# Split pieces of the expert passes in four buffers in place of six, and a seventeenth half slot in the weight ring

## Chip, cores and metric

The kernel runs on one core of one Trainium2 chip. The metric is the device time of one execution, in microseconds (us). The time before is the median of 3 runs.

## What is computed

Two layers of a streaming encoder on 256 tokens of width 1024, in float32. Layer 0 is differential attention and a dense SwiGLU; layer 1 is gated linear attention and a SwiGLU over 8 experts, of which every token uses two. Nearly all weights are the experts'. The part that the change touches, cut from the reference:

```
def swiglu(x, w1, w3, w2):
    return (jax.nn.silu(x @ w1) * (x @ w3)) @ w2

def moe_swiglu(h, router_w, w1, w3, w2):
    logits = (xf @ router_w).astype(jnp.float32)
    top_val, top_idx = lax.top_k(logits, TOP_K)
    gates = jax.nn.softmax(top_val, axis=-1)
    ...
    y = lax.map(expert_block, (buf_tok.reshape(n_blocks, EXPERT_BLOCK), block_exp))
    y = y.reshape(P, D) * buf_g[:, None].astype(y.dtype)
    out = jax.ops.segment_sum(y, buf_tok, num_segments=N + 1)[:N]
```

With D = 1024 and a hidden width of 3584, one expert has 44 MB of weights, all eight 352 MB.

## The kernel before, in words

Attention, the dense SwiGLU and the gated linear attention fill the first 528 us of the span. Then come the **expert passes**, one for each expert. An expert's weights are cut into 21 slots of 2 MB (`stream_of_expert`, by chunks of 1024, 1024, 1024 and 512 hidden columns: w1, w3, then w2), each slot into 4 pieces of 1024 columns and each piece into 2 **parts** of 128x512. SP streams the weights from HBM in half slots of 1 MB, in the order in which they are used. Half n goes to place n modulo the length of `HOMES`: 12 places are the ring's six slots, and 4 lie in tiles beside it (`beside_x`, `beside_out`, `beside_w`, `beside_lo`), 16 in all. From the 17th half on, SP waits until the half that lay there has been used (`wait_left`, L781 and L786). The first halves that go beside the ring wait until what lay in that memory is dead (`wait_vacated`).

The order of the passes is fixed by `KINDS` and `run_of_passes`: A, B, A, A, B, C (its first 12 slots), B, C (the rest), B. I call these passes 0 to 7, with pass 5 in two pieces, 5a and 5b, around pass 6. The experts are given to the passes by their number of tokens.

- **Kind A** (passes 0, 2, 3) has up to 128 tokens. Its product needs more than one rounded matmul: each part of the weights is split into a high and a low piece. ACT copies the raw part, rounded, to `hi_piece` (L2183), DVE subtracts it from the raw part to `lo_piece` (L2977), and PE then does three matmuls of 512 columns with them (L1658, L1659, L1660).
- **Kind C** (pass 5) does the same for 128 tokens, and has 32 more, for which PE reads the raw weights with unsplit matmuls (L1575, L1589).
- **Kind B** (passes 1, 4, 6, 7) has up to 64 tokens and reads the raw weights alone (L1731, L1743). ACT and DVE do almost nothing in it.

`DEPTH` = 6 parts have a buffer each for their pieces, in pairs: `hi_first`, `hi_second`, `hi_third`, and the same for `lo`. Semaphores hold the three engines together: ACT's copy of part Q waits for `w_free`, which PE raises after the third matmul of part Q - `DEPTH`; DVE waits for `hi_done`; PE waits for `lo_done`. The same `lo_done` lets SP refill the half slot.

Each engine runs its instructions in the order written. In `expert`, at each piece q, ACT and DVE first split up to `EAHEAD` = `DEPTH` - 1 parts beyond q's first part (`split_to`), and then do what is due at q:

- the **silu** (L2276, ACT) of a chunk, at the first piece of its w3, after PE has finished w1
- the **product** with w3's result (L3105, DVE), at the last piece of w3. It waits for `w_free` of that piece
- the **turn**: two pieces later (four in the first chunk) PE transposes the hidden values (L1676), ACT copies them (L2288) and DVE takes their low part (L3113)
- at a pass's start the output of the pass before: raw (L3025 or L3012, DVE), high (L2238 or L2234, ACT), low (L3036, DVE), and from the eighth piece on four additions to the result (L3052, DVE), one a piece
- in pass 0 the gates (L2887 to L2891), the places of the experts and of the tokens (`places`, L2912 to L2922, and L2932 to L2938), in passes 0, 2, 3 and 5 a dispatch of tokens (L2865, DVE), and near the end of a pass the next tokens gathered (PE L1490, ACT L2221 and L2223, DVE L2998 to L3003)
- at the start of pass 3 eight registers are loaded by ACT (L2359, L2360), four each by PE and DVE.

The wait that holds `split_to` back, in the code of ACT:

```
act.wait_ge(w_free, PIECES + max(Q - DEPTH + 1, FQ))
A(hi_piece(Q), raw_piece(SPLITS[r], q, j), ACT.Copy).then_inc(hi_done, 1)
```

Of the kernel before, what the change touches and what calls it, by code (L numbers as in the profile page):

```python
# [13 lines left out]
ACT = mybir.ActivationFunctionType  # L14
AX_X = mybir.AxisListType.X
F32 = mybir.dt.float32
F32R = mybir.dt.float32r
I32 = mybir.dt.int32

P = 128  # L20
# [28 lines left out]
SUB = 1024  # L49
# [3 lines left out]
AHEAD = PIECES - 1  # L53
PART = 512
PIECE_PARTS = SUB // PART
DEPTH = 6
EAHEAD = DEPTH - 1

BASE = "ABAABCBB"
# [68 lines left out]
def build(nc, t):  # L128
# [50 lines left out]
    GQ = 4 * len(gkeys)  # L179
# [1 line left out]
    BY_TOKENS = (2, 3)  # L181
    GSLOTS = 3
    HALVES = 2 * SLOTS
    BESIDE = ("x", "out", "w", "lo")
    HOMES = list(range(8)) + [HALVES + i for i in range(len(BESIDE) - 1)] + list(range(8, HALVES + 1))
    HOMES[-1] = HALVES + BESIDE.index("lo")


    proj_rank = {k: i + 1 for i, k in enumerate([k for k in order if k[0][:-1] in ("in", "out")])}
# [8 lines left out]
    with ExitStack() as ctx:  # L198
        def sb(name, shape, dt=F32):
            return ctx.enter_context(nc.sbuf_tensor(name, shape, dt))  # L200

        def sem(name):
            return ctx.enter_context(nc.semaphore(name))
# [16 lines left out]
            w_hi = of_splits.enter_context(nc.sbuf_tensor("w_hi", [P, PIECES, SUB], F32R))  # L220
            w_lo = of_splits.enter_context(nc.sbuf_tensor("w_lo", [P, PIECES, SUB], F32R))
        hi_first = sb("hi_first", [P, 2, PART], F32R)
        hi_third = sb("hi_third", [P, 2, PART], F32R)
        lo_third = sb("lo_third", [P, 2, PART], F32R)
        hi_second = sb("hi_second", [P, 2, PART], F32R)
        beside_w = sb("beside_w", [P, 2 * SUB])
        lo_first = sb("lo_first", [P, 2, PART], F32R)
        lo_second = sb("lo_second", [P, 2, PART], F32R)
        beside_lo = sb("beside_lo", [P, 2 * SUB])
# [4 lines left out]
        beside_x = sb("beside_x", [P, 2 * SUB])  # L234
# [17 lines left out]
        beside_out = sb("beside_out", [P, 2 * SUB])  # L252
# [25 lines left out]
        rt = sb("rt", [P, 9, TT * NE])  # L278
# [27 lines left out]
        landed_second = [sem(f"landed_second{i}") for i in range(SLOTS)]  # L306
        landed_beside = [sem(f"landed_beside{i}") for i in range(len(BESIDE))]
        s_ada = sem("s_ada")
# [69 lines left out]
        g_free = sem("g_free")  # L378
# [9 lines left out]
        s_lge = sem("s_lge")  # L388
# [8 lines left out]
        s_g2e = sem("s_g2e")  # L397
        s_y = sem("s_y")
        s_lgm = sem("s_lgm")
        s_rexp = sem("s_rexp")  # L400
        hi_done = sem("hi_done")
        lo_done = sem("lo_done")
        slot_left = sem("slot_left")
# [90 lines left out]
        xc = work[:, 1, 1536:1792].rearrange("p (k n) -> p k n", k=KT)  # L494
        y_rawx = work[:, 1, 512:1024]
        hid_1 = [w[:, :, :, :].rearrange("p c b n -> p c (b n)") for w in (hid_hi, hid_lo)]
        beside = (beside_x, beside_out, beside_w, beside_lo)
        hg_1 = [w[:, :, :].rearrange("p (b k) s -> p b (k s)", b=2) for w in (hg_hi, hg_lo)]
        heads_hi, heads_lo = [w[:, :, :, :].rearrange("p c b (h s) -> p (c b h) s", s=S) for w in (hid_hi, hid_lo)]
        o_hi = h_hi[:, :, :].rearrange("p t (k s) -> p (t k) s", s=S)  # L500
# [29 lines left out]
        def ffn_width(f):  # L530
            return min(FW, FFN - f * FW)
# [18 lines left out]
        def slot_view(i, k, n):  # L550
            return ring[:, i % SLOTS, 0:k * n].rearrange("p (k n) -> p k n", k=k)
# [74 lines left out]
        def hi_piece(Q):  # L626


            pair, one = divmod((Q - FQ) % DEPTH, 2)
            return (hi_first, hi_second, hi_third)[pair][:, one, :]  # L630

        def lo_piece(Q):

            pair, one = divmod((Q - FQ) % DEPTH, 2)
            return (lo_first, lo_second, lo_third)[pair][:, one, :]

        def half_no(m, i, h):

            return 2 * (stream_no[m, i] if m < NE else m * PER + i) + h
# [32 lines left out]
        def home(n):  # L672


            at = HOMES[n % len(HOMES)]
            return (PRE + at // 2) % SLOTS, at % 2, at - HALVES
# [84 lines left out]
        def arrived(n):  # L761

            r, h, further = home(n)
            return landed_beside[further] if further >= 0 else (landed, landed_second)[h][r]

        def wait_half(eng, n):


            r, h, further = home(n)
            before = len(range(r, PRE, SLOTS)) if further < 0 and h == 0 else 0  # L770
            eng.wait_ge(arrived(n), 16 * (before + n // len(HOMES) + 1))

        def wait_left(eng, n):


            pair, h = divmod(n - len(HOMES), 2)
            m, i = STREAM[pair] if pair < len(STREAM) else divmod(pair, PER)
# [13 lines left out]
        @block.sync  # L791
        def _(sp):
            sp.dma_start(x_rows, t["x"][0].rearrange("(t p) d -> p t d", p=P)).then_inc(s_xin, 16)

            def wait_used(key):

                kind, f = key
                if key in by_columns:
                    sp.wait_ge(s_row, by_columns.index(key) + 1)
                elif kind.startswith("ada"):  # L800
                    sp.wait_ge(ada_used, ada_rank[key])
                elif kind in ("w1", "w3", "w2"):
                    sp.wait_ge(lo_done, fpiece[kind, f, ffn_width(f) // P - 1] + 1)
                elif key in gkeys:
                    sp.wait_ge(g_lo, 4 * gkeys.index(key) + 4)
                else:
                    sp.wait_ge(s_fill, 2 * proj_rank[key])

            def load(i, key):
                if i >= SLOTS:  # L810
                    wait_used(order[i - SLOTS])
                src, k, n = source(key)
                sp.dma_start(slot_view(i, k, n), src).then_inc(landed[i % SLOTS], 16)

            def load_half(key, half):

                i = index[key]
                src, k, n = source(key)
                own = slice(4 * half, 4 * half + 4)
                signal = landed[i] if half else s_early[in_halves.index(key)]  # L820
                sp.dma_start(slot_view(i, k, n)[:, own, :], src[:, own, :]).then_inc(signal, 16)

            for i, key in enumerate(order):
                if key in in_halves:
                    load_half(key, 0)
                else:
                    load(i, key)
                if key == by_columns[3]:
                    for late in in_halves:
                        load_half(late, 1)  # L830
                if key == ("w1", 1):
                    sp.wait_ge(s_o, H)
                    sp.dma_start(ba_row[:, :], t["gla_b_a"][0:1, :].to_broadcast([P, 512])).then_inc(s_late, 16)
                    sp.dma_start(wa1[:, :, :], t["gla_w_a1"][0].rearrange("(k p) n -> p k n", p=P)).then_inc(s_late, 16)
                    sp.dma_start(wa2[:, :], t["gla_w_a2"][0]).then_inc(s_late, 16)

            sp.wait_ge(s_blank, 1)
            sp.dma_start(router[:, :, 0:NE], t["moe_router"][0].rearrange("(k p) n -> p k n", p=P)).then_inc(s_router, 16)

            def wait_vacated(what):  # L840

                if what == "x":
                    sp.wait_ge(g_free, 4 * len(IN1))
                elif what == "lo":
                    sp.wait_ge(s_ht, 4)
                else:
                    sp.wait_ge(s_gn, 8)

            ids = [0]
            for m, i in STREAM:  # L850
                for h in range(2):
                    n = half_no(m, i, h)
                    if n >= len(HOMES):
                        wait_left(sp, n)
                    elif HOMES[n] >= HALVES:
                        wait_vacated(BESIDE[HOMES[n] - HALVES])
                    elif HOMES[n] % 2 == 0:
                        wait_used(order[PRE - SLOTS + HOMES[n] // 2])
                    load_expert_half(sp, ids[m], KINDS[m], i, h, n)
                if m == 0 and i >= PER - NE + 1:  # L860
                    j = len(ids)
                    sp.wait_ge(s_places, 1)
                    ids.append(sp.value_load(ovi[0:1, j:j + 1], min_val=0, max_val=NE - 1))
# [940 lines left out]
        def _(act):  # L1804
            A = nc.scalar.activation
# [368 lines left out]
            def split_to(Q_end, Q_last):  # L2174

                while tiles_done[0] <= min(Q_end, Q_last):
# [3 lines left out]
                    if q % 2 == 0 and j == 0:  # L2180
                        wait_half(act, half_no(SPLITS[r], q // PPC, q % PPC // 2))
                    act.wait_ge(w_free, PIECES + max(Q - DEPTH + 1, FQ))
                    A(hi_piece(Q), raw_piece(SPLITS[r], q, j), ACT.Copy).then_inc(hi_done, 1)  # L2183
# [22 lines left out]
                tt, half = divmod(n, 2)  # L2206
                A(h_hi[:, tt, half * 512:(half + 1) * 512], psum[H_BANKS[n]][:, :], ACT.Copy).then_inc(s_hth, 1)
            act.wait_ge(s_lgm, 1)
            A(rt[:, 4, :], rt[:, 4, :], ACT.Exp).then_inc(s_rexp, 1)
            link(A(small[:, 1, 15:16], ones[:, 0:1], ACT.Silu))  # L2210

            def gathered(g):
# [166 lines left out]
        def _(dve):  # L2379
# [503 lines left out]
                                ALU.subtract).then_inc(s_htl, 1)  # L2883
            def first_gates():

                dve.wait_ge(s_rexp, 1)
                link(v.tensor_tensor(ex, ex, sel, ALU.mult))  # L2887
                link(v.tensor_reduce(mx[:, 2:4], ex, AX_X, ALU.add))
                link(v.reciprocal(mx[:, 4:6], mx[:, 2:4]))
                for tt in range(TT):  # L2890
                    last = v.tensor_scalar(gate[:, tt, :], ex[:, tt, :], mx[:, 4 + tt:5 + tt], None, ALU.mult)  # L2891
                last.then_inc(s_gs, 1)
                dve.wait_ge(s_gs, 1)
# [325 lines left out]
```

## Time and profile before

| what | value |
|---|---|
| median of 3 runs (lowest to highest) | 1421.16 us (1420.32 to 1421.85) |
| the profiled execution | 1420.05 us, its span 1418.3 us |
| PE busy | 1378.7 us (97%) |
| DVE busy | 909.1 us (64%) |
| ACT busy | 749.4 us (53%) |
| read from HBM | 472.46 MB, 334 GB/s over the span |
| mean granted clock | 0.994 of full |

The shares are means over stages with different limits. The expert passes begin at 528 us of the span; passes 0 to 7 then start, by PE's first matmul with a new pass's weights, at 528, 655, 734, 858, 988, 1066 (5a), 1164 (pass 6), 1243.5 (5b) and 1326 us. An engine's idle time is put down to the releaser that the profile infers last, and matmuls are shown overlapping (a part's matmuls start 0.23 us apart and are drawn 0.39 us long), so intervals below are taken from start to start.

### The profile page before, as it was taken

To read this page: it belongs to the slowest core of one execution; us is meant where nothing else is said; L and a number is where in the kernel's file an instruction comes from. 1 tells how busy PE (TensorE), PEld (TensorE's weight loads), DVE (VectorE), ACT (ScalarE), POOL (GpSimd) and SP (SyncE) were. 2 spreads that over 40 slices of the span, in tenths; PEclk is the share of its full clock that TensorE was granted. 3 is DMA by queue.
4 is the path that set the end of the run, shared out by engine and by line. 5 is a ranking of instruction groups with operands and counts; after the bars stand their busy time and mean duration, and the time that the engine had idled before them with its cause. 6 is when DMAs were issued, how large, how long until landed. Compare 5 with 4: busy or idle time off the path is not lost.

```text
span 1418.3 us, 20736 instructions
## 1 busy us (share of the span) xinstructions
PE 1378.7 (97%) x7870; PEld 1007.5 (71%) x7870; DVE 909.1 (64%) x1534; ACT 749.4 (53%) x1288; POOL 10.6 (1%) x45
## 2 busy tenths in 40 slices
PE   6999999999999999999999999999999999989997
PEld 4875899999888988786458887887446764357443
DVE  2468887778986669996039998998107740067401
ACT  3366654444564569893039997996006730067100
POOL 0000000000000100000000000000000000000000
PEclk9999999999999999999999999999999999999998
DMA  9885756789776349999999999999999979999895
GB/s 343 320 320 194 262 208 239 295 297 348 270 253 228 122 176 366 336 358 347 408 413 414 406 412 414 406 394 326 409 408 409 415 284 415 408 406 409 324 407 223
DMA packets 146273, 474.92 MB, mean 335 GB/s; under 512 B 9181, under 2 KB 11370, under 8 KB 131834
## 3 DMA queue, kind: packets, MB, share of 16 engines
q1 hardware_dynamic: 144800, 472.28, 86.8%
q8 instruction: 66, 1.08, 0.3%
q10 hardware_dynamic: 1370, 1.25, 0.3%
q14 instruction: 37, 0.30, 0.1%
HBM read 472.46 MB, written 1.05 MB: 334 GB/s over the span
## 4 chain that ended last, share of the span: by engine, by line
PE 75%; DVE 15%; DMA 5%; ACT 2%; issue 1%; SPq 1%; ACTq 1%; DVEq 0%
PE bank L1743 13%; PE bank L1658 11%; PE bank L1660 10%; PE bank L1659 10%; PE bank L1731 6%; DVE ada_acc L2428 4%; DVE w_lo L2629 4%; DMA ring<-in_ffn_w 3%; PE bank L1034 2%; PE bank L997 2%; PE bank L991 2%; PE bank L1575 2%; DMA ring<-in_moe_w 2%; PE bank L1297 1%; PE bank L1490 1%; PE bank L1299 1%
## 5 line engine op out<-in xcount | busy, mean ns | idle before, releaser
L3153 DVE TENSOR_TENSOR work<-work,bank 128x512 f32<-128x512 f32 (+1 forms) x16 | 9.9, 622 | 231.6 <-PE bank L1743 231.6
L1743 PE MATMUL bank<-ring,work 128*64 128x512 f32 (+1 forms) x744 | 149.8, 552 | 0.0
L2977 DVE TENSOR_TENSOR lo_first<-ring,hi_first 128x512 fp32r<-128x512 f32 x172 | 112.2, 687 | 40.5 <-ACT hi_first L2183 40.3
L2977 DVE TENSOR_TENSOR lo_second<-ring,hi_second 128x512 fp32r<-128x512 f32 x172 | 112.3, 688 | 16.2 <-ACT hi_second L2183 15.5
L2183 ACT ACTIVATE hi_first<-ring 128x512 fp32r<-128x512 f32 x172 | 106.8, 634 | 28.9 <-DMA ring<-in_moe_w 14.2
L2183 ACT ACTIVATE hi_second<-ring 128x512 fp32r<-128x512 f32 x172 | 106.2, 633 | 24.3 <-PE bank L1660 18.5
L2977 DVE TENSOR_TENSOR lo_third<-ring,hi_third 128x512 fp32r<-128x512 f32 x168 | 109.9, 688 | 11.1 <-ACT hi_third L2183 10.3
L1743 PEld LDWEIGHTS bank<-ring,work 128*64 128x64 f32 x744 | 54.5, 137 | 86.6 <-issue 79.2
L2183 ACT ACTIVATE hi_third<-ring 128x512 fp32r<-128x512 f32 x168 | 103.7, 634 | 17.0 <-PE bank L1660 10.3
L2428 DVE SCALAR_TENSOR_TENSOR ada_acc<-ring,c_act,ada_acc 128x512 f32<-128x512 f32 x140 | 105.1, 751 | 3.9
L1211 PE MATMUL bank<-hg_hi,w_hi 128*128 128x256 f32 x336 | 95.9, 285 | 2.1 <-DVE rstd L2675 2.1
L2629 DVE TENSOR_TENSOR w_lo<-ring,w_hi 128x1024 fp32r<-128x1024 f32 x66 | 78.2, 1220 | 28.9 <-ACT w_hi L1851 28.8
L1212 PE MATMUL bank<-hg_lo,w_hi 128*128 128x256 f32 x336 | 95.0, 283 | 0.0
L1213 PE MATMUL bank<-hg_hi,w_lo 128*128 128x256 f32 x336 | 95.0, 283 | 0.0
L1851 ACT ACTIVATE w_hi<-ring 128x1024 fp32r<-128x1024 f32 x66 | 66.0, 1048 | 44.2 <-DMA ring<-in_ffn_w 39.5
L2323 ACT ACTIVATE work<-bank 128x512 f32<-128x512 f32 (+1 forms) x16 | 8.7, 544 | 147.1 <-PE bank L1754 147.1
L1731 PE MATMUL bank<-ring,work 128*64 128x512 f32 x320 | 73.4, 595 | 0.5 <-DMA ring<-in_moe_w 0.5
L1211 PEld LDWEIGHTS bank<-hg_hi,w_hi 128*128 128x128 f32 x336 | 64.4, 192 | 3.0 <-DVE rstd L2675 2.9
L1658 PE MATMUL bank<-hi_first,tokens_hi 128*128 128x512 f32 x152 | 61.6, 405 | 3.3 <-DVE lo_first L2977 2.1
L1212 PEld LDWEIGHTS bank<-hg_lo,w_hi 128*128 128x128 f32 x336 | 64.5, 192 | 0.0
L1213 PEld LDWEIGHTS bank<-hg_hi,w_lo 128*128 128x128 f32 x336 | 64.4, 192 | 0.0
L1658 PE MATMUL bank<-hi_second,tokens_hi 128*128 128x512 f32 x152 | 59.9, 394 | 0.7 <-DVE lo_second L2977 0.7
(550 smaller groups left out, 3320.5 us busy)
## 6 DMA issues: line engine op xcount, KB each, us to landing
ring<-in_moe_w SPq DMA_DIRECT2D x252, 1024.0 KB, 14.0
ring<-in_ada_w SPq DMA_DIRECT2D x24, 2048.0 KB, 12.9
ring<-in_ffn_w SPq DMA_DIRECT2D x15, 2048.0 KB, 8.6
beside_x<-in_moe_w SPq DMA_DIRECT2D x21, 1024.0 KB, 14.4
beside_out<-in_moe_w SPq DMA_DIRECT2D x21, 1024.0 KB, 14.6
beside_w<-in_moe_w SPq DMA_DIRECT2D x21, 1024.0 KB, 15.9
beside_lo<-in_moe_w SPq DMA_DIRECT2D x21, 1024.0 KB, 15.5
ring<-in_gla_w_in SPq DMA_DIRECT2D x6, 2048.0 KB, 13.1
```

The source lines that it names most:

```text
L1211: mm(out, whi[:, k, :], hg_hi[:, k, :], start=(k == 0), stop=False)
L1212: mm(out, whi[:, k, :], hg_lo[:, k, :], start=False, stop=False)
L1213: last = mm(out, wlo[:, k, :], hg_hi[:, k, :], start=False, stop=(k == KT - 1))
L1658: mm(out[:, :], xhi, whi, start=first, stop=False)
L1659: mm(out[:, :], xhi, wlo, start=False, stop=False)
L1660: mm(out[:, :], xlo, whi, start=False, stop=end).then_inc(w_free, 1)
L1731: last = mm(psum[down_bank(m)][half * HALF:(half + 1) * HALF, :], x, w[:, half * 512:(half + 1) * 512], start=(c == 0 and part == 0 and p ...
L1743: last = mm(psum[0 if what == "w1" else 6][h * HALF:(h + 1) * HALF, 0:hw], xb[:, k, :], w[:, h * hw:(h + 1) * hw], start=(k == 0), stop=(k ...
L2183: A(hi_piece(Q), raw_piece(SPLITS[r], q, j), ACT.Copy).then_inc(hi_done, 1)
L2428: step = v.scalar_tensor_tensor(acc, w[:, k, :], c_act[:, k:k + 1], acc, ALU.mult, ALU.add)
L2629: v.tensor_tensor(split_tile(w_lo, q), raw_tile(q), split_tile(w_hi, q).bitcast(F32), ALU.subtract).then_inc(lo_done, 1)
L2977: v.tensor_tensor(lo_piece(Q), raw_piece(SPLITS[r], q, j), hi_piece(Q).bitcast(F32), ALU.subtract).then_inc(lo_done, 1)
```

## The change

`DEPTH` goes from 6 to 4. `hi_third` and `lo_third` (4 KB per partition each) go, and the 8 KB hold a new tile `beside_mid`, which takes a 1 MB half slot. It stands in `HOMES` before `beside_lo`, so the ring has 17 places. The first half that goes there waits until all 32 weight pieces of the gated linear attention have been used (`g_free`). One semaphore is merged into another (`s_rexp` into `s_lge`).

```
-DEPTH = 6
+DEPTH = 4
 EAHEAD = DEPTH - 1
...
-    BESIDE = ("x", "out", "w", "lo")
-    HOMES = list(range(8)) + [HALVES + i for i in range(len(BESIDE) - 1)] + list(range(8, HALVES + 1))
-    HOMES[-1] = HALVES + BESIDE.index("lo")
+    BESIDE = ("x", "out", "w", "mid", "lo")
+    HOMES = list(range(8)) + [HALVES, HALVES + 1, HALVES + 2] + list(range(8, HALVES)) + [HALVES + 3, HALVES + 4]
...
-        hi_third = sb("hi_third", [P, 2, PART], F32R)
-        lo_third = sb("lo_third", [P, 2, PART], F32R)
+        beside_mid = sb("beside_mid", [P, 2 * SUB])
...
-            return (hi_first, hi_second, hi_third)[pair][:, one, :]
+            return (hi_first, hi_second)[pair][:, one, :]
...
-            return (lo_first, lo_second, lo_third)[pair][:, one, :]
+            return (lo_first, lo_second)[pair][:, one, :]
...
                 if what == "x":
                     sp.wait_ge(g_free, 4 * len(IN1))
+                elif what == "mid":
+                    sp.wait_ge(g_free, GQ)
                 elif what == "lo":
                     sp.wait_ge(s_ht, 4)
...
-            A(rt[:, 4, :], rt[:, 4, :], ACT.Exp).then_inc(s_rexp, 1)
+            A(rt[:, 4, :], rt[:, 4, :], ACT.Exp).then_inc(s_lge, 1)
...
-                dve.wait_ge(s_rexp, 1)
+                dve.wait_ge(s_lge, 2)
```

PE's instructions keep their order. On ACT and DVE everything that is due at a piece moves ahead of two parts' splits. ACT at the start of pass 3, before (a row's x2 is two parts; TENSOR_LOAD and ISA load a register):

```order
L2183 ACTIVATE hi_first<-ring 128x512 [waits w_free,landed_second3]
L2183 ACTIVATE hi_first<-ring 128x512 [waits w_free]
L2183 ACTIVATE hi_second<-ring 128x512 [waits w_free] x2
L2359 TENSOR_LOAD ovi [waits s_ovf]
L2359 ISA x2
```

and with the change:

```order
L2182 ACTIVATE hi_first<-ring 128x512 [waits w_free,landed_second1]
L2182 ACTIVATE hi_first<-ring 128x512 [waits w_free]
L2358 TENSOR_LOAD ovi [waits s_ovf]
L2358 ISA x2
```

Before, four parts of pass 3 (one half slot) are copied ahead of the register loads, now two. DVE at a product and the turn that follows it (pass 2, second chunk), before:

```order
L2977 TENSOR_TENSOR lo_first<-ring,hi_first 128x512 [waits hi_done] x2
L3105 TENSOR_TENSOR work<-work,bank 128x512 [waits w_free,s_esl]
L3105 TENSOR_TENSOR work<-work,bank 128x512
L2977 TENSOR_TENSOR lo_second<-ring,hi_second 128x512 [waits hi_done] x2
L2977 TENSOR_TENSOR lo_third<-ring,hi_third 128x512 [waits hi_done] x2
L2977 TENSOR_TENSOR lo_first<-ring,hi_first 128x512 [waits hi_done] x2
L3113 TENSOR_TENSOR hid_lo<-bank,hid_hi 128x512 [waits s_hdh]
```

and with the change:

```order
L2976 TENSOR_TENSOR lo_first<-beside_mid,hi_first 128x512 [waits hi_done] x2
L3104 TENSOR_TENSOR work<-work,bank 128x512 [waits w_free,s_esl]
L3104 TENSOR_TENSOR work<-work,bank 128x512
L2976 TENSOR_TENSOR lo_second<-beside_mid,hi_second 128x512 [waits hi_done] x2
L2976 TENSOR_TENSOR lo_first<-beside_lo,hi_first 128x512 [waits hi_done] x2
L2976 TENSOR_TENSOR lo_second<-beside_lo,hi_second 128x512 [waits hi_done] x2
L3112 TENSOR_TENSOR hid_lo<-bank,hid_hi 128x512 [waits s_hdh]
```

The pattern is the same, but the product stands two parts earlier in the stream of weights: when it waits for PE to finish w3, two parts with both pieces lie ahead of PE in place of four.

## Rows read from the trace of the kernel before

**Rows 1.** Busy time by window: PE, PEld, DVE, ACT, POOL, granted clock, DMA share, GB/s

```profile
735.00:860.00 125.00, 124.57 (x584) 103.29 (x583) 118.14 (x194) 111.00 (x187) 0.00 (x0) 1.00 1.02 410
...
860.00:880.00 20.00, 17.92 (x71) 13.97 (x70) 17.65 (x29) 16.07 (x28) 0.00 (x0) 0.91 1.03 413
...
1140.00:1160.00 20.00, 20.00 (x111) 14.02 (x110) 12.84 (x19) 11.86 (x19) 0.00 (x0) 1.00 0.67 241
```

**Rows 2.** Timeline, pass 2, a silu: start, duration, engine, instruction

```profile
770.99 1.07 ACT L2276 ACTIVATE work<-bank 128x512 f32<-128x512 f32 x2
771.94 1.15 ACT L2183 ACTIVATE hi_first<-ring 128x512 fp32r<-128x512 f32 x2
```

**Rows 3.** Timeline, pass 2, a product and the turn after it

```profile
777.73 0.39 PE L1658 MATMUL bank<-hi_third,tokens_hi 128*128 128x512 f32 x1
...
777.99 1.25 ACT L2183 ACTIVATE hi_third<-ring 128x512 fp32r<-128x512 f32 x2
...
781.13 0.39 PE L1658 MATMUL bank<-hi_third,hid_hi 128*128 128x512 f32 x1
...
781.40 1.28 DVE L3105 TENSOR_TENSOR work<-work,bank 128x512 f32<-128x512 f32 x2
...
782.60 1.29 DVE L2977 TENSOR_TENSOR lo_second<-ring,hi_second 128x512 fp32r<-128x512 f32 x2
...
784.72 0.48 PE L1658 MATMUL bank<-hi_second,hid_hi 128*128 128x512 f32 x1
785.00 1.09 ACT L2288 ACTIVATE hid_hi<-bank 128x512 fp32r<-128x512 f32 x2 [0.32 <-PE bank L1676]
...
786.21 1.28 DVE L3113 TENSOR_TENSOR hid_lo<-bank,hid_hi 128x512 fp32r<-128x512 f32 x2
...
787.41 0.68 DVE L2977 TENSOR_TENSOR lo_second<-ring,hi_second 128x512 fp32r<-128x512 f32 x1
```

**Rows 4.** Timeline, the start of pass 3

```profile
861.31 1.15 ACT L2183 ACTIVATE hi_third<-beside_lo 128x512 fp32r<-128x512 f32 x2 [3.92 <-PE bank L1660]
861.97 0.69 DVE L2977 TENSOR_TENSOR lo_third<-beside_lo,hi_third 128x512 fp32r<-128x512 f32 x1 [3.86 <-ACT hi_third L2183]
...
862.81 0.47 PE L1658 MATMUL bank<-hi_third,tokens_hi 128*128 128x512 f32 x1 [1.31 <-DVE lo_third L2977]
...
863.90 1.34 ACT L2238 ACTIVATE hid_hi<-work,gcol 128x512 fp32r<-128x512 f32 x2 [0.40 <-DVE work L3025]
...
867.00 1.41 DVE L3036 SCALAR_TENSOR_TENSOR hid_lo<-work,gcol,hid_hi 128x512 fp32r<-128x512 f32 x2
```

**Rows 5.** Timeline: first and last instruction of `places`, a dispatch, a gather

```profile
571.36 0.17 DVE L2912 COPY rt<-rt 128x8 f32<-128x8 f32 x1
...
573.63 0.17 DVE L2922 CAST ovi<-rt 128x8 int32<-128x8 f32 x1
...
950.74 0.61 DVE L2865 TENSOR_SCALAR Pm<-slot_no,pos_m 128x64 fp32r<-128x64 f32 x3
...
951.75 0.41 DVE L2865 TENSOR_SCALAR mid_places<-slot_no,pos_m 128x64 fp32r<-128x64 f32 x2
...
976.00 0.28 ACT L2221 ACTIVATE work<-bank 128x128 f32<-128x128 f32 x1 [1.15 <-PE bank L1490]
...
978.02 0.34 ACT L2223 ACTIVATE work<-bank 128x64 f32<-128x64 f32 x1
```

**Rows 6.** Timeline of PE, the ends of passes 1 and 6

```profile
727.28 7.09 PE L1731 MATMUL bank<-ring,work 128*64 128x512 f32 x32
734.29 0.50 PE L1658 MATMUL bank<-hi_first,tokens_hi 128*128 128x512 f32 x1
...
1233.60 5.43 PE L1731 MATMUL bank<-ring,work 128*64 128x512 f32 x24
...
1243.54 0.56 PE L1658 MATMUL bank<-hi_first,tokens_hi 128*128 128x512 f32 x1 [2.11 <-DVE lo_first L2977]
...
1246.89 0.53 PE L1660 MATMUL bank<-hi_second,tokens_lo 128*128 128x512 f32 x1
```

More of the change, by code:

```diff
@@ L399, in build @@
         s_lgm = sem("s_lgm")
-        s_rexp = sem("s_rexp")
         hi_done = sem("hi_done")
@@ L496, in build @@
         hid_1 = [w[:, :, :, :].rearrange("p c b n -> p c (b n)") for w in (hid_hi, hid_lo)]
-        beside = (beside_x, beside_out, beside_w, beside_lo)
+        beside = (beside_x, beside_out, beside_w, beside_mid, beside_lo)
         hg_1 = [w[:, :, :].rearrange("p (b k) s -> p b (k s)", b=2) for w in (hg_hi, hg_lo)]
```

## The prediction

> **What bounds the kernel now.** I read the windows first, then the timeline of PE, ACT and DVE at the places where something interrupts the split, then the ends of the passes. In pass 2 PE is busy for 124.6 of 125 us, while DVE has 118.1 and ACT 111.0, and the DMA share is 1.02 [rows 1]. So three things are near their limit at once, but PE alone has no gaps: the A passes are PE-bound, by a small margin. DMA is full there and still not waited for, since the ring has a store. In 1140 to 1160 us the DMA share is 0.67 [rows 1]: the ring is full and the DMA waits for the kernel. Up to there no half slot was late, so whatever makes an A pass longer before that moves the end by as much. Then comes pass 6, of kind B, in which PE uses weights faster than they come. From the last run of w2 to the first matmul of the next pass, pass 1 took 734.29 - 727.28 = 7.01 us and pass 6 took 1243.54 - 1233.60 = 9.94 us [rows 6]: the one place where PE runs dry, by 2.9 us.
>
> **The loop of buffers.** One part costs PE (781.13 - 777.73)/5 = 0.68 us [rows 3]. Let S be the start of part Q+1. ACT's copy into the buffer that part Q left starts at S + 0.26 (777.99 against 777.73) [rows 3]. DVE follows 0.66 us after ACT's start and PE 0.84 us after DVE's (861.31, 861.97, 862.81) [rows 4]. So part Q+N is ready at S + 1.76. PE wants it at S + (N-1) x 0.68: with six buffers S + 3.40, with four S + 2.04. The **slack** is 1.64 us before and 0.28 us after. It is still positive, so undisturbed parts cost nothing. What matters is each interruption longer than 0.28 us, and the most that one can add is 2 x 0.68 = 1.36 us.
>
> **Part by part: a chunk of an A pass.**
> - Silu. Its two steps take ACT 0.95 us (770.99 to 771.94) [rows 2]. With four buffers it stands behind the copy of part Q+3, which starts at S(Q) + 0.26 and takes 0.52 when ACT does not wait (two of 0.63 are drawn over 1.15 [rows 2]). The next copy starts at S(Q) + 1.73 and its part is ready 1.50 later, at 3.23; PE wants it at 4 x 0.68 = 2.72. **0.5 us**. Six buffers: wanted at 4.08, no stall.
> - Product. It starts 0.27 us after the start of the first matmul beyond w3, and the next low part 1.20 us after it (781.13, 781.40, 782.60) [rows 3]; that part is ready at 0.27 + 1.20 + 0.84 = 2.31. Ready ahead lie four parts now (2.72 us), with the change two (1.36 us). **0.95 us**.
> - Turn. After the transposes PE goes on at 784.72; ACT's copies start at 785.00, DVE's at 786.21, the next low part at 787.41 [rows 3], so it is ready at 784.72 + 2.69 + 0.84, which is 3.53 later. PE's next four parts last 2.82 (the first starts slowly). **0.7 us**. With six buffers the limit is 4.18.
>
> Together 2.15 us a chunk: 3 full chunks in each of 3 A passes give 19.4. A half-width chunk has a product of one step, 0.27 + 0.60 + 0.84 = 1.71 against 1.36, so about 0.4, three times: 1.2. In pass 5 the silu is covered by PE's 32-token matmuls; I take 0.95 + 0.5 for three chunks and 0.35 for the last: 4.7. **Sum 25.3 us.**
>
> **Starts of passes.** In pass 3 ACT loads registers for 3.9 us and PE waits [rows 4]. Two parts fewer lie ahead, so all of 1.36 is added: 1.4. Then the output of pass 2: ACT's high step delays copies by about 1.24, behind a copy that starts at S + 0.26: ready at S + 0.26 + 0.52 + 1.24 + 1.50 = 3.52 against 2.72, 0.8; DVE's low step of 1.4 (two of 0.75 drawn) gives S + 0.92 + 0.60 + 1.3 + 0.84 = 3.66, 0.9 [rows 4]. Passes 2 and 5 have half that work, 0.5 each. **Sum 4.1 us.**
>
> **Long blocks.** `places` holds DVE for 571.36 to 573.8, 2.4 us, more than either slack: 1.36 added. The dispatch of pass 3 holds it 1.4 us (950.74 to 952.1): 1.4 - 0.28 = 1.1. The gather of pass 3 holds ACT from 976.00 to 978.3 and starts 0.28 behind PE: 0.28 + 2.3 + 1.50 = 4.1 against 2.82, 1.3; DVE's part of it I take as 1.05 [rows 5]. **Sum 4.8 us.**
>
> **Small blocks** of the same sort (gates, token tables, the other dispatches and gathers, the four additions in passes 2, 3 and 5): about nine. Each costs between 0 and 1.36 us, so 0 to 12 together; most are near half the length of those above, and I take 0.65 each: **6 us**.
>
> **The seventeenth half slot.** 1.049 MB at 410 GB/s [rows 1] is 2.56 us. In pass 5a the ring is full; with one more place the DMA is 2.56 us ahead when pass 6 begins, and 2.56 of the 2.9 us at its end go. The clock fell right behind that wait: nine matmuls start from 1243.54 to 1246.89, 0.42 us apart against 0.68/3 = 0.23 [rows 6]; that is 1.5 us that may go as well. Below it is 0 (if another late half follows), above 4.1; I take 4.1, since little of the wait is left. In A passes the raw halves are released two parts (0.5 MB) later, which costs nothing while the ring has a store. `beside_mid`'s first load waits for the last use of the attention's pieces, ahead of `beside_lo` on SP, whose own wait is later still, so it delays nothing. The merged semaphore is nothing: two signals in ACT's order, DVE waits for the second.
>
> **Sum**: 25.3 + 4.1 + 4.8 + 6 - 4.1 = 36 us on the profiled execution's 1420.05: **1456 us**. That execution is 1.1 us under the median, within what the runs differ. About 0.2% (3 us) is what a measurement of this kernel can tell from no change.
>
> **Rivals.**
> 1. *The clock.* The stalls come in pairs, 0.95 and 0.7 us a few us apart, like those that preceded a half clock at the start of pass 3: 860 to 880 us has a granted clock of 0.91, a cost of 0.09 x 20 = 1.8 us [rows 1]. At ten of the twelve full chunks that is 18 more: **1474**. Against it: that fall followed a gap of 1.3 us with a second one behind it [rows 4], longer than any chunk stall worked out above. The Trainium skill ("TensorE: Matmul & The Clock Gate", section "A second HAM failure mode: psum-queue depth-cycling") tells of a kernel in which frequent small idle times made the clock swing between its levels; by that rule this rival would hold, and the trace agrees only at the two places named.
> 2. *The loop does not close.* If in the presence of full DMA ACT and DVE take 0.1 us longer each than at the places I measured, the slack of 0.28 us is nearly gone, and every wobble costs. At 0.05 us for each of 4 x 168 = 672 parts: 34 more, **1490**. For it: a slack of 0.28 is a sixth of before. Against it: the rows used are from full DMA already.
> 3. *The stalls overlap.* Where one stall lets the other engines catch up, the next is shorter. At half the price of all of them, 20 - 4: **1436**.
> 4. *Faster.* The parts that PE now lacks are not on its path: the split engines start an interruption while PE is itself held (transposes, gathers, spreads), so fewer buffers cost under 0.05 us a place, and the half slot's 4.1 us are all that is left: **1416**. It decides from the point where the sum of stalls is under 4 us. Against it stand the product's 2.31 us with only 1.36 us of work ahead of PE, twelve times, and a wait on PE's own `w_free` that can't start earlier. The Trainium skill ("Trainium Kernel Development and Optimization", section "Best Practices") asks for double buffering, and has no word for more; by that, four parts would do as well as six and this case would be the likely one. The trace speaks against it.
> 5. *Both cancel*, or the half slot is worth nothing and the stalls little: **1421**.
>
> **How the numbers follow.** Forecast 0.62; rival 1: 0.13; rival 2: 0.06; rival 3: 0.13; rival 4: 0.03; rival 5: 0.03. The forecast's own range is its unknowns: small blocks 0 to 12 (-6, +6), the half slot 0 to 4.1 (+4), and some 0.1 us in each of 45 chunk stalls (4.5 either way): 1446 to 1468. With rivals 1 and 3 the range is 1436 to 1474; outside lie rivals 2, 4, 5 and the rims of the others, under 2 in 10. Slower: 0.94; same 0.03; faster 0.03.
>
> **What would show it.** Right: before each product's next part PE waits about 1 us for DVE (`lo`), and DVE in turn for ACT; full chunks are 2 us longer; passes 0, 2 and 3 grow by 8 to 14 us each, pass 3 most, pass 5 by 5 to 7, passes 1, 4 and 7 by nothing; the gap at the end of pass 6 is under 1 us. Wrong: PE gaps in the middle of w1 or w2 (rival 2), a granted clock under 0.98 in the A passes (rival 1), A passes within 2 us of before (rival 4), or an end of pass 6 as dry as before.

## The result and the profile after

| what | before | with the change |
|---|---|---|
| median of the runs | 1420.74 us (4 runs, 1418.08 to 1421.85) | 1447.74 us (4 runs, 1447.14 to 1449.46) |
| ratio | 1 | 1.0197, 95% interval 1.0183 to 1.0211 |
| span of the profiled execution | 1418.3 us | 1447.7 us |

The change costs 27 us by the medians, and 29.4 by the two profiled executions (1420.05 and 1449.46 us), by whose traces the parts below are counted. 36 were forecast; the result lies inside the range of 1436 to 1474. Of the page of the changed kernel, four groups of the split in its fifth part:

```profile
L2976 DVE TENSOR_TENSOR lo_first<-ring,hi_first 128x512 fp32r<-128x512 f32 x242 | 158.1, 690 | 44.6 <-ACT hi_first L2182 42.0
L2182 ACT ACTIVATE hi_first<-ring 128x512 fp32r<-128x512 f32 x242 | 150.0, 633 | 61.3 <-PE bank L1659 48.6
...
L1657 PE MATMUL bank<-hi_first,tokens_hi 128*128 128x512 f32 x224 | 91.3, 408 | 10.0 <-DVE lo_first L2976 7.5
L1657 PE MATMUL bank<-hi_second,tokens_hi 128*128 128x512 f32 x224 | 89.1, 398 | 9.3 <-DVE lo_second L2976 9.3
```

(Lines of `kernel.py` stand one lower with the change: L2182 is what L2183 was, L1657 what L1658 was.) A step of ACT takes 633 ns and one of DVE 690, as before. What is new is idle time: PE waits for DVE's low parts, ACT waits for PE (`L1659` is the matmul that frees a buffer), DVE for ACT. Each engine waits for the next one in the ring of buffers.

The lengths of the passes, by PE's first matmul of each (the same instruction in both traces; pass 0 counts from its first matmul with split weights, at 529.8 us of the span before; passes 2 and 3 follow each other):

| pass | 0 | 1 | 2 | 3 | 4 | 5a | 6 | 5b | 7 to the end |
|---|---|---|---|---|---|---|---|---|---|
| before | 125.8 | 78.7 | 124.2 | 129.0 | 78.7 | 97.8 | 79.4 | 82.1 | 92.7 |
| after | 135.3 | 78.7 | 133.6 | 138.5 | 78.7 | 101.0 | 77.0 | 80.5 | 93.1 |
| change | +9.5 | 0 | +9.4 | +9.5 | 0 | +3.2 | -2.4 | -1.6 | +0.4 |

The remaining 1.5 us stand before pass 0, and most of them belong to no edit: in 380 to 390 us, well ahead of the expert passes, the changed trace has a granted clock of 0.83 where the trace before has 1.00, which puts PE 1.2 us behind. All traces of this study but those of before and of experiment 7 have that stretch. In pass 5b it is the other way round: the trace before has two slow stretches there, in which PE runs at half clock, the changed one none.

Busy time by window: PE, PEld, DVE, ACT, POOL, granted clock, DMA share, GB/s; three windows of before, one of the changed kernel.

```profile
380.00:390.00 10.00, 8.28 (x55) 6.77 (x54) 9.62 (x19) 6.41 (x14) 0.00 (x0) 1.00 1.05 386
1240.00:1250.00 10.00, 7.89 (x29) 5.44 (x26) 7.19 (x12) 7.21 (x13) 0.00 (x0) 0.83 1.03 410
1250.00:1260.00 10.00, 8.48 (x47) 3.16 (x46) 5.93 (x10) 1.43 (x3) 0.00 (x0) 0.83 1.03 402
...
380.00:390.00 10.00, 8.13 (x45) 6.85 (x44) 9.63 (x19) 5.93 (x13) 0.00 (x0) 0.83 1.05 387
```

The next fence is the timeline of the changed kernel in the second chunk of pass 2, the counterpart of [rows 2, 3]: start, duration, engine, instruction, and in brackets the idle time before it with its releaser.

```profile
784.67 1.07 ACT L2275 ACTIVATE work<-bank 128x512 f32<-128x512 f32 x2
785.62 1.15 ACT L2182 ACTIVATE hi_first<-ring 128x512 fp32r<-128x512 f32 x2
786.29 1.29 DVE L2976 TENSOR_TENSOR lo_first<-ring,hi_first 128x512 fp32r<-128x512 f32 x2 [0.80 <-ACT hi_first L2182]
787.13 0.47 PE L1657 MATMUL bank<-hi_first,tokens_hi 128*128 128x512 f32 x1 [0.31 <-DVE lo_first L2976]
...
795.40 0.39 PE L1657 MATMUL bank<-hi_first,hid_hi 128*128 128x512 f32 x1
795.67 1.29 DVE L3104 TENSOR_TENSOR work<-work,bank 128x512 f32<-128x512 f32 x2
...
796.88 1.29 DVE L2976 TENSOR_TENSOR lo_second<-beside_mid,hi_second 128x512 fp32r<-128x512 f32 x2
797.71 0.47 PE L1657 MATMUL bank<-hi_second,hid_hi 128*128 128x512 f32 x1 [0.78 <-DVE lo_second L2976]
...
800.05 0.48 PE L1657 MATMUL bank<-hi_first,hid_hi 128*128 128x512 f32 x1
800.33 1.08 ACT L2287 ACTIVATE hid_hi<-bank 128x512 fp32r<-128x512 f32 x2 [0.32 <-PE bank L1675]
...
801.45 1.29 DVE L3112 TENSOR_TENSOR hid_lo<-bank,hid_hi 128x512 fp32r<-128x512 f32 x2 [0.71 <-ACT hid_hi L2287]
802.65 1.28 DVE L2976 TENSOR_TENSOR lo_first<-ring,hi_first 128x512 fp32r<-128x512 f32 x2
803.48 0.47 PE L1657 MATMUL bank<-hi_first,hid_hi 128*128 128x512 f32 x1 [0.46 <-DVE lo_first L2976]
```

The product starts 0.27 us after PE's first matmul beyond w3 (795.67 against 795.40), and the part behind it is ready at 797.71, which is 2.31 after 795.40: to the hundredth what was worked out from [rows 3]. PE had two parts to do, 1.36 us, so it loses 0.95. (The profile's bracket says 0.78, since it draws the last matmul to its modelled end; from start to start beyond the 0.23 us of a matmul it is 0.94. I count stalls that way.) The silu costs 0.48, the turn 0.61. Stalls of over 0.25 us between the split's matmuls: 6 before, 4.8 us together, and 44 after, 33.3 us together. Behind each of them PE's second matmul starts 0.31 us after the first in place of 0.23 (797.71 and 798.02), so a stall costs some 0.08 us more than its length.

At the end of pass 6 the run of w2 that took 9.94 us to the next matmul [rows 6] takes 1274.10 - 1266.59 = 7.51 us:

```profile
1266.59 7.09 PE L1730 MATMUL bank<-ring,work 128*64 128x512 f32 x32
1274.10 0.47 PE L1657 MATMUL bank<-hi_first,tokens_hi 128*128 128x512 f32 x1 [0.42 <-DVE lo_first L2976]
```

### The profile page after: what moved, and what is told of

Read it like the earlier page. It is cut to its first block, busy times and chain, and to the rows that moved or that the text cites. A ratio compares the mean times of both kernels' runs of the same rounds, so it can differ in the third digit from the quotient of the medians.

```text
span 1447.7 us, 20736 instructions
## 1 busy us (share of the span) xinstructions
PE 1388.7 (96%) x7870; PEld 1004.7 (69%) x7870; DVE 924.6 (64%) x1534; ACT 753.5 (52%) x1288; POOL 10.5 (1%) x45
## 3 DMA queue, kind: packets, MB, share of 16 engines
q8 instruction: 66, 1.08, 0.3%
q10 hardware_dynamic: 1370, 1.25, 0.3%
HBM read 472.46 MB, written 1.05 MB: 327 GB/s over the span
## 4 chain that ended last, share of the span: by engine, by line
PE 67%; DVE 21%; DMA 5%; ACT 4%; issue 2%; ACTq 1%; SPq 0%; DVEq 0%
PE bank L1742 13%; PE bank L1657 8%; PE bank L1659 8%; PE bank L1658 8%; PE bank L1730 6%; DVE ada_acc L2427 4%; DVE w_lo L2628 4%; DMA ring<-in_ffn_w 3%; DVE lo_first L2976 3%; PE bank L1033 2%; PE bank L996 2%; PE bank L990 2%; DVE lo_second L2976 2%; PE bank L1574 2%; DMA ring<-in_moe_w 2%
## 5 line engine op out<-in xcount | busy, mean ns | idle before, releaser
L2976 DVE TENSOR_TENSOR lo_first<-ring,hi_first 128x512 fp32r<-128x512 f32 x242 | 158.1, 690 | 44.6 <-ACT hi_first L2182 42.0
L2182 ACT ACTIVATE hi_first<-ring 128x512 fp32r<-128x512 f32 x242 | 150.0, 633 | 61.3 <-PE bank L1659 48.6
L2976 DVE TENSOR_TENSOR lo_second<-ring,hi_second 128x512 fp32r<-128x512 f32 x242 | 162.0, 689 | 16.0 <-ACT hi_second L2182 15.7
L2182 ACT ACTIVATE hi_second<-ring 128x512 fp32r<-128x512 f32 x242 | 151.3, 633 | 22.2 <-PE bank L1659 12.9
L1657 PE MATMUL bank<-hi_first,tokens_hi 128*128 128x512 f32 x224 | 91.3, 408 | 10.0 <-DVE lo_first L2976 7.5
L1657 PE MATMUL bank<-hi_second,tokens_hi 128*128 128x512 f32 x224 | 89.1, 398 | 9.3 <-DVE lo_second L2976 9.3
L1658 PE MATMUL bank<-lo_first,tokens_hi 128*128 128x512 f32 x224 | 88.0, 393 | 0.0
L1659 PE MATMUL bank<-hi_first,tokens_lo 128*128 128x512 f32 x224 | 87.9, 392 | 0.0
L1658 PE MATMUL bank<-lo_second,tokens_hi 128*128 128x512 f32 x224 | 87.6, 391 | 0.0
L1659 PE MATMUL bank<-hi_second,tokens_lo 128*128 128x512 f32 x224 | 87.5, 391 | 0.0
```

Source lines behind the costliest of these rows:

```text
L1657: mm(out[:, :], xhi, whi, start=first, stop=False)
L1658: mm(out[:, :], xhi, wlo, start=False, stop=False)
L1659: mm(out[:, :], xlo, whi, start=False, stop=end).then_inc(w_free, 1)
L2976: v.tensor_tensor(lo_piece(Q), raw_piece(SPLITS[r], q, j), hi_piece(Q).bitcast(F32), ALU.subtract).then_inc(lo_done, 1)
```

## The experiments

**1. Four buffers without the seventeenth place.** The edit against the changed kernel:

```
-    BESIDE = ("x", "out", "w", "mid", "lo")
+    BESIDE = ("x", "out", "w", "lo")
-    ... + list(range(8, HALVES)) + [HALVES + 3, HALVES + 4]
+    ... + list(range(8, HALVES)) + [HALVES + 3]
```

> Four buffers, but sixteen places for half slots: the split's half of the change alone. Theory A (each interruption of ACT or DVE longer than the slack stalls PE, and the seventeenth place gives back about 4 us at the end of pass 6 and behind it): 27 + 4 = 31 us above before, 1451 to 1452 us; passes 0, 2 and 3 as with the whole change (135, 272 us for 2 and 3 together), pass 6 back at 79.4 us and pass 5b at 82 us with its stretch of half clock. Rival B (the place is worth nothing, the shorter passes 5b and 6 come from the shifted phase of the DMA): 1447 to 1448 us, pass 6 at 77 us.

Measured: 1450.57 us, ratio to before 1.0211 (1.0198 to 1.0224). Passes 0, 2 with 3, and 5a take 135.2, 271.7 and 101.2 us, within half a us of the whole change. Pass 6 takes 79.4 us, and its end is as dry as before:

```profile
1265.42 5.38 PE L1730 MATMUL bank<-ring,work 128*64 128x512 f32 x24
1271.26 1.94 PE L1730 MATMUL bank<-ring,work 128*64 128x512 f32 x8 [0.46 <-DMA ring<-in_moe_w]
1275.30 0.47 PE L1657 MATMUL bank<-hi_first,tokens_hi 128*128 128x512 f32 x1 [2.10 <-DVE lo_first L2976]
```

1275.30 - 1265.42 is 9.88 us, against 9.94 before and 7.51 with the seventeenth place. So the place is worth 2.4 us here, and the four buffers cost 30. But pass 5b took 80.5 us here too: the half clock behind that wait was missing though the wait was there, and theory A, which had pass 5b at 82 us, was wrong in this. Rival B falls with pass 6. So a full wait does not bring the slow stretch each time, and the 1.5 us that the forecast gave the place for it are not shown to be its gain. (All nine traces are counted in the last section.)

**2. Five buffers, sixteen places.**

```
-DEPTH = 6
+DEPTH = 5
```

> Five buffers, sixteen places. Theory A: every stall of the changed kernel shrinks by one part, 0.68 us, and not below zero. The product's 0.94 us becomes 0.26, the silu's 0.47 and the turn's 0.62 vanish, the stall by the places table goes from 1.93 to 1.25 (before: 0.84). Over the passes that is 4 to 6 us above before: 1424 to 1427 us. Rival B (the cost is proportional to the buffers lost, half of 31 us): about 1436 us. Rival C (any buffer lost slows every part): over 1440 us.

Measured: 1427.63 us, ratio 1.0043 (1.003 to 1.0056), 0.6 us above theory A's range and far from both rivals. Pass 0 takes 128.7 us, passes 2 and 3 257.2 (before 125.8 and 253.3). The trace has 14 stalls of over 0.25 us in place of 44. In pass 2 two are left above 0.25 us, both behind a full product and of 0.26 to 0.27 us, which is what was said; the third product's is 0.17, and silu and turn have none. The stall at the places is 1.48 where 1.25 was expected. The first buffer taken away costs 7 us, the second 23: the cost is a row of thresholds, not a rate.

**3. The kernel before with the register loads in pass 4.**

```
-    MORE_IN = 3
+    MORE_IN = 4
```

> The kernel before, with the loads of registers at the start of pass 4 (kind B, in which ACT and DVE have nothing to do) in place of pass 3. Theory A: the stalls at the start of pass 3 (1.47 and 0.93 us) and the half clock behind them (1.5 us) go, PE's own four loads stay: 3 to 4 us below before, 1417 us. Rival B (what follows the loads, the raw output of the pass before, stalls PE as long): within 1 us of before.

Measured: 1417.02 us (12 runs), ratio 0.9984 (0.9973 to 0.9994): 3.3 us faster than before, and the fastest kernel of this study. Passes 2 and 3 shrink from 253.3 to 250.9. The stalls of 0.58, 1.47 and 0.93 us at the start of pass 3 are gone, and one of 0.63 appears behind the low output. PE's own four loads did not stay cheap, though. At the start of pass 4 they put 1.9 us into PE's time, about half of what goes at the start of pass 3:

```profile
985.87 1.94 PE L1743 MATMUL bank<-beside_x,work 128*64 128x512 f32 x8 [1.83 <-issue]
```

Pass 5b, 80.5 us, is again without its half clock: 1.5 us that do not belong to the move. So the trace gives the move itself 2.4 us, and theory A's 3 to 4 was met by the median with the help of the clock.

**4. The same move in the changed kernel** (the same edit).

> The changed kernel with the same move of the register loads. Theory A: two parts fewer lie ahead there, so the loads cost 1.4 us more than before the change, and their move gives more: 4.5 to 6 us below the changed kernel, 1442 to 1443 us. Rival B (as above, another interruption takes their place, more so with less slack): under 2 us below it, 1446 us or more.

Measured: 1446.72 us, ratio to before 1.0178 (1.0165 to 1.0191), against 1.0197 (1.0183 to 1.0211) for the changed kernel: the intervals overlap, so by time alone the gain is not told from nothing. The spans of the profiled executions are 1447.7 and 1445.1 us, and the trace places 2.4 us of that: passes 2 and 3 go from 272.1 to 269.6. In place of 1.94, 1.44 and 0.94 us at the start of pass 3 stand 0.66 and 1.06, and 1.06 is behind the low output, whose price the forecast had at 0.9:

```profile
879.93 0.50 PE L1657 MATMUL bank<-hi_second,tokens_hi 128*128 128x512 f32 x1 [0.50 <-DVE lo_second L2976]
...
884.57 0.47 PE L1657 MATMUL bank<-hi_first,tokens_hi 128*128 128x512 f32 x1 [0.91 <-DVE lo_first L2976]
```

Theory A's 4.5 to 6 us did not come; the number is rival B's (under 2 us below). Its reason fits only in part. PE's loads cost 1.75 us at the start of pass 4, about what they cost before pass 3:

```profile
1015.19 1.94 PE L1742 MATMUL bank<-beside_mid,work 128*64 128x512 f32 x8 [1.68 <-issue]
```

And the stall behind the low output did not come with the move: experiment 1 has it at the same place with the loads in pass 3 (1.07 us, at 887.20), and experiments 5 and 6, with six buffers, have it two parts later (1.08 and 1.07). It is missing in the traces of before and of the changed kernel, which run at half clock just there: a slow PE does not outrun the split.

**5. Six buffers, fifteen places.**

```
-    BESIDE = ("x", "out", "w", "lo")
+    BESIDE = ("x", "out", "w")
...
+    HOMES = list(range(8)) + [HALVES, HALVES + 1, HALVES + 2] + list(range(8, HALVES))
```

> Six buffers, fifteen places (beside_lo unused): one half slot less than before. Theory A (a half slot is 2.56 us of DMA time, and PE runs dry only at the end of pass 6): pass 6 takes 79.4 + 2.6 = 82.0 us, nothing else changes, 1422.5 to 1424 us in all. Passes 1 and 4 stay at 78.7 us if their margin is over 2.6 us. Rival B (the seventeenth place gained through something else than its size): pass 6 as before, under 1421.5 us. Rival C (the ring is near its limit everywhere): passes 1 and 4 longer too, 1428 us or more.

Measured: 1427.4 us, ratio 1.0063 (1.0047 to 1.008), 8 us above before, twice what theory A said, and near rival C. Pass 6 takes 81.9 us, as forecast (82.0). But pass 1 takes 79.9 (+1.2), pass 4 79.2 (+0.4), passes 2 with 3 254.3 (+1.1) and pass 5a 98.8 (+1.0). PE runs dry at the end of pass 1 too, where it never did before [rows 6]:

```profile
735.07 0.47 PE L1657 MATMUL bank<-hi_first,tokens_hi 128*128 128x512 f32 x1 [1.13 <-DVE lo_first L2976]
```

So the sixteenth place stands just above the need of passes 1 and 4. These passes' excess sums to 6.3 us with pass 5b's 0.2. That is all that the two profiled executions differ by (1426.54 and 1420.05 us); the 8 us are the difference of the medians.

**6. Six buffers, two more steps behind each product.** DVE multiplies the identity into the buffer that it fills next; the results do not depend on it.

```
                         last.then_inc(s_ea, 1)
+                        for _ in range(2):
+                            wide_id = ident[:, :].rearrange("p (o c) -> p o c", o=1).to_broadcast([P, 4, P])
+                            link(v.tensor_tensor(lo_piece(piece_no(m, q, 0) + DEPTH).rearrange("p (o c) -> p o c", o=4), wide_id, wide_id, ALU.mult))
```

> Six buffers as before, but behind each of the 16 products DVE does two more steps of 128x512 (each some 0.75 us with its wait for itself) into the buffer that it fills next, which leaves the results as they are. Theory A: what counts is the length of the interruption against the work that lies ahead of PE. The part after the product is ready at 2.31 + 1.5 = 3.8 us, four parts last 2.72: 1.1 us at each of 12 full products and 0.5 at the half ones, 15 us in all: 1433 to 1438 us, by a kernel that has all six buffers. Rival B (the changed kernel pays for something else in the four buffers, the pairing or the loop itself): the extra steps are hidden, within 2 us of before.

Measured: 1433.35 us, ratio 1.01 (1.0083 to 1.0117): 14 us, at the low edge of theory A, and rival B falls. A kernel with all six buffers stalls in the same way once the interruption is long enough. Pass 3, first chunk:

```profile
895.77 1.28 DVE L3105 TENSOR_TENSOR work<-work,bank 128x512 f32<-128x512 f32 x2
...
896.97 1.41 DVE L3109 TENSOR_TENSOR lo_first<-ident 128x512 fp32r<-128x512 f32 x2
...
898.41 1.29 DVE L2977 TENSOR_TENSOR lo_first<-ring,hi_first 128x512 fp32r<-128x512 f32 x2
...
899.25 0.47 PE L1658 MATMUL bank<-hi_first,tokens_hi 128*128 128x512 f32 x1 [0.97 <-DVE lo_first L2977]
```

From start to start that is a stall of 1.13 us (1.1 was worked out). The other first chunks have 1.0 to 1.6. In the later chunks the part behind the product is the first that PE wants after its own transposes of the turn (0.87 us), which I had not counted. In the second chunk of pass 2 they cover all but 0.2 us, and the stall, 0.60 us at 796.40, comes behind the low part of the turn instead, since DVE has not caught up. Four other full chunks have 0.6 there too; at three places 0.52 to 1.16 us are left behind the transposes, and the half chunks of the A passes have 0.76 to 0.77 behind theirs.

**7. Four buffers, one more step behind each product** (the same edit to the changed kernel, with `range(1)`).

> The changed kernel with one more such step of DVE behind each product. Theory A: its slack is used up there, so the step's 0.75 us come on top of 0.94 in full, 16 times: 12 us above the changed kernel, 1459 to 1461 us, with stalls of 1.7 us. Rival B (the stalls overlap with others, half of it): 1453 to 1455 us.

Measured: 1457.65 us, ratio to before 1.0274 (1.0257 to 1.0291). That is 9.9 us above the changed kernel by the two medians, and 11.3 if each is taken against the kernel before as it ran beside it (1420.74 and 1419.32 us); theory A said 12, rival B 6 to 8. At each of the full products the stall is now 1.66 or 1.67 in place of 0.94, at the half ones of the A passes 1.07 in place of 0.34:

```profile
795.50 1.28 DVE L3104 TENSOR_TENSOR work<-work,bank 128x512 f32<-128x512 f32 x2
...
796.70 0.69 DVE L3108 TENSOR_TENSOR lo_second<-ident 128x512 fp32r<-128x512 f32 x1
797.42 1.29 DVE L2976 TENSOR_TENSOR lo_second<-beside_mid,hi_second 128x512 fp32r<-128x512 f32 x2
...
798.26 0.47 PE L1657 MATMUL bank<-hi_second,hid_hi 128*128 128x512 f32 x1 [1.51 <-DVE lo_second L2976]
```

Of the step's 0.72 us (796.70 to 797.42), all 0.72 arrive at PE: with the slack used up, DVE's time is PE's time. Passes 0, 2 with 3, 5a and 5b grow by 2.7, 5.4, 1.4 and 0.6 us, 10.1 together. Fifteen stalls grow by 0.72 or 0.73 each, 10.9 in all; the sixteenth product, the half one of pass 5b, shows none. About half of the difference is the slow stretch at the start of pass 3, which this trace does not have.

The row of products, by the work ahead of PE and the length of the interruption:

| kernel | parts ahead | ready after | stall worked out | measured |
|---|---|---|---|---|
| before | 4 (2.72 us) | 2.31 | 0 | none |
| five buffers | 3 (2.04) | 2.31 | 0.27 | 0.25 to 0.27, at others 0.17 |
| changed | 2 (1.36) | 2.31 | 0.95 | 0.94 |
| changed, one step more | 2 (1.36) | 3.03 | 1.67 | 1.67 |
| six, two steps more | 4 (2.72) | 3.8 | 1.1 | 1.03 to 1.55 in first chunks; in later ones mostly covered, and 0.6 behind the turn |

## Why the prediction was right, and where it was off

The terms of the sum, against the growth of PE's intervals from the trace before to the changed one:

| term | forecast | in the traces |
|---|---|---|
| chunks | 25.3 | 19.0 |
| starts of passes | 4.1 | 1.6 |
| long blocks | 4.8 | 3.9 |
| small blocks | 6 | 3.0 |
| half slot: DMA time | -2.6 | -2.4 |
| half slot: clock (pass 5b) | -1.5 | -2.5 |
| small growth in the split passes | none | 4.9 |
| before pass 0, and from pass 7 on | none | 1.9 |
| sum | 36 | 29.4 |

The small growth is the 0.08 us behind each stall, 3 us, and stalls too short to be counted. So the stalls that were listed cost 27.5 us in place of 40, a third less, and what nobody had listed brought the total nearer to the forecast. The mechanism held; that the total is as near as it is, is partly luck. The range is a little narrow for its own terms: 6, 4.1 and 4.5 above 1456 are 1470, not 1468.

**The bound and the loop: right.** PE bounds the A passes, a longer A pass moves the end, and undisturbed parts cost nothing with four buffers: between the interruptions the changed trace has PE's parts 0.68 us apart. The slack of 0.28 us is enough in the steady loop, and nearly every interruption is longer. Experiments 2, 6 and 7 move the two sides of the comparison (work ahead, length of the interruption) one at a time, and the stall follows.

**Chunks (25.3 us forecast).** The product's 0.95 was measured at 0.94 at each full product that the trace shows between split matmuls; the silu's 0.5 at 0.47; the turn's 0.7 at 0.62. In pass 2 these add up to 5.3 us, where 6.9 had been forecast. What failed is the count. The first chunk's turn does not stall: PE turns the slots behind it (0.55 us of its own work), and the first silu in pass 2 lies behind the spread. In pass 5 only the products and one silu stall: 0.94, 0.46, 0.94 in 5a, 0.94 in 5b, 3.3 us in place of 4.7. I priced each interruption as if PE did nothing but parts around it; where PE has work of its own there, that work is slack.

**Starts of passes (4.1 us).** The loads' stall was expected to grow by 1.36 us. It did, but in front of the first part, and so it counts in pass 2: PE's own loads, whose gap was 0.58 us, now take 1.94, while the stalls of 1.47 and 0.93 stay at 1.44 and 0.94.

```profile
878.84 0.47 PE L1657 MATMUL bank<-hi_first,tokens_hi 128*128 128x512 f32 x1 [1.78 <-issue]
...
880.24 1.15 ACT L2182 ACTIVATE hi_second<-ring 128x512 fp32r<-128x512 f32 x2 [3.87 <-PE bank L1659]
...
881.74 0.47 PE L1657 MATMUL bank<-hi_second,tokens_hi 128*128 128x512 f32 x1 [1.27 <-DVE lo_second L2976]
```

The high and low outputs, priced at 0.8 and 0.9 for pass 3, added nothing there and 0.34 in pass 2. The low one's stall of 1.07 is no price of the four buffers: experiments 5 and 6 have it with six, and in the traces of before and of the changed kernel the slow stretch hides it (experiment 4). So passes 0, 2 and 3 grew alike, where I had pass 3 grow most.

**Long blocks (4.8 us).** The places: 0.84 before, 1.93 after, so 1.1 for 1.36. The dispatch of pass 3 stalls PE by 0.92 where nothing did before, for 1.1, and a stall of 0.27 behind the turn that follows is gone; its gather 1.19 and 0.94, for 1.3 and 1.05. Size right, each a little high.

**Small blocks (6 us forecast).** The trace shows the gates at 0.60, the first dispatch at 0.31, two gathers in pass 0 at 0.70 and 0.39, and an addition each at 0.34 or 0.35 in passes 2 and 3 (three of them): about 3 us. This is the second term that was mis-sized, a guess at the middle of a range of 0 to 12.

**The half slot (-4.1 us).** The DMA's 2.56 us were measured as 2.4 by experiment 1. The 1.5 us of clock are not shown to belong to it. The reading that a shorter wait would keep the clock up agreed with the changed trace (pass 5b shorter by 1.6 us), but experiments 1, 2 and 3 have the wait in full and pass 5b at 80.5, 80.1 and 80.5 us. The prediction also saw only one of the two slow stretches that the trace before has in pass 5b. Both together cost 3.0 us; at full clock a stall of some 1.0 us stands near the start of that pass with four buffers and with six, and the changed kernel pays 0.94 more behind the product. That is why pass 5, for which 5 to 7 us were forecast, grew by 3.2 in its first piece and shrank by 1.6 in its second.

**The rivals.** The clock did not follow the stalls. With 44 of them the changed trace has a mean granted clock of 0.994, as before, and one slow stretch in the expert passes where before has three. It is so in all runs: the means lie between 0.991 and 0.997 for the 24 runs of before beside the experiments, between 0.994 and 0.996 for the four with the change, and between 0.996 and 0.998 for the four of experiment 7, which has the longest stalls. What the Trainium skill says in "TensorE: Matmul & The Clock Gate", section "A second HAM failure mode: psum-queue depth-cycling", of frequent small idle times does not show at stalls of 0.3 to 1.9 us here. The loop closed (rival 2). The stalls did overlap with other work in places (rival 3), but they came to two thirds of what was forecast for them and not to half. Rival 4 leaned on the double buffering of the Trainium skill ("Trainium Kernel Development and Optimization", section "Best Practices"), which is no measure of depth: six parts, five and four all overlap the transfers with the work, and lie at 1420, 1428 and 1451 us.

## What to carry to other kernels

In a ring of buffers between engines, work out the slack: the time that the parts ahead keep the last engine busy, less the way of a freed buffer through the other engines. Then list everything that the feeding engines do in between and compare each, one by one, with that slack; as long as the slack stays positive, a buffer that is taken away costs nothing in the steady loop, and at each entry of the list that is longer than the slack it costs the difference. Where the consumer has work of its own near such an entry, add it to the slack, and try long entries (register loads) in a stage that does not use the ring; here that gave 2.4 us by the trace, since the engine that bounds the kernel has loads of its own.

## What the runs showed of the hardware that I had not expected

- The half clock behind a wait of PE is not the same in each execution. Of the nine traces, six have the wait of over 2 us at the end of pass 6, and the granted clock falls right behind it in two (before and experiment 5); of the three with a shorter wait it falls there in none. The gaps around the register loads of pass 3 stand in seven traces, and the clock falls behind them in two (before and the changed kernel). So one profile of each kernel would have given 1.5 us to the seventeenth place, and nine do not tell whether a shorter wait makes the fall rarer.
- A slow stretch does not cost its full price where the other engines are behind. At the start of pass 3 it slows eight or nine matmuls by 0.20 us each and takes away a stall of 1.07: pass 3 has 138.5 us with it and 138.1 without (experiment 1).
- Register loads are not a fixed price for PE, but one from another starting point. The same four loads took 0.58 us of PE's time with six buffers, 1.26 with five and 1.94 with four: one part, 0.68, more for each buffer less. In all seven traces with the loads in pass 3, PE's next matmul starts 3.8 us after DVE's low step of the last part ahead of them (854.70 to 858.50 before, 861.07 to 864.87 with five buffers, 875.04 to 878.84 with the change; 854.70 and 875.04 are the second steps of the x2 rows below), and 3.7 us in pass 4 (982.18 to 985.87, 1011.51 to 1015.19). So their time runs from the moment at which that part is ready and not from PE's last matmul, and the parts that lie ahead of PE hide it. At the end of pass 3 the gather has just used that up, which is why they are dear in pass 4 with six buffers too.

```profile
854.00 1.40 DVE L2977 TENSOR_TENSOR lo_third<-ring,hi_third 128x512 fp32r<-128x512 f32 x2
858.50 0.47 PE L1658 MATMUL bank<-hi_first,tokens_hi 128*128 128x512 f32 x1 [0.43 <-DVE lo_second L2977]
...
874.36 1.37 DVE L2976 TENSOR_TENSOR lo_second<-ring,hi_second 128x512 fp32r<-128x512 f32 x2
```

- The ring of half slots has a threshold as well: with six buffers the sixteenth place is worth 8 us by the medians (6.5 by the traces), and with four buffers the seventeenth 2.4.
